# Chunk outputs of the linear-attention groups made seven steps behind their decays instead of eight

### Which function is being tuned?

```python
def gla_chunked(q, k, v, log_alpha, s0):
    b = jnp.cumsum(la, axis=2)
    q_dec = q * jnp.exp(b)
    k_dec = k * jnp.exp(-b)
    scores = jnp.where(causal, jnp.einsum('bnlhd,bnshd->bnhls', q_dec, k_dec), 0.0)
    o_intra = jnp.einsum('bnhls,bnshe->bnlhe', scores, v)
    u = jnp.einsum('bnlhd,bnlhe->bnhde', k_end, v)
    # s_{n+1} = d_n * s_n + u_n over all chunks
    s_final, s_prev = lax.scan(step, s0, (decay, u))
    o_inter = jnp.einsum('bnlhd,bnhde->bnlhe', q_dec, s_prev)
    return (o_intra + o_inter), s_final
# mlstm_chunked has the same shape, with a normaliser column and a division:
#    h = num / max(|den|, exp(-m_row))
# afterwards, for all heads:
#    y = head_rmsnorm(y_raw, head_norm_g) * gate
```

### Which lines change?

The constant LAG, the distance in steps between a chunk's decays and its outputs, goes from 8 to 7 in all four engines' loops. The first output chunk of group g moves from step 5g + 8 to step 5g + 7, which is the step right behind the scans, and the loop has 38 steps instead of 39.

```diff
 NG = 6
 NF = 5 * NG
-LAG = 8
+LAG = 7
 RING_AT = [0, 1, 2, 7]
```

### What does the profiler show before the change?

The page is one execution under the profiler, slowest core; times in us unless marked ns, Lnnn a source line. Parts: engine busy times, 40 slices in busy tenths (PEclk is TensorE's granted clock), DMA queues, the critical chain, the costliest instruction groups (busy, mean ns, idle before and its releaser), DMA issues.

```text
span 2604.7 us, 42817 instructions; the slowest of 8 cores (2579.4 to 2604.7 us)
## 1 busy us (share of the span) xinstructions
PE 2074.1 (80%) x14718; PEld 1186.4 (46%) x14718; DVE 1148.1 (44%) x1914; ACT 1049.7 (40%) x2034; POOL 381.6 (15%) x443
## 2 busy tenths in 40 slices
PE   4467348998864899999998816898886599999996
PEld 3132124564432566666654303465443256665543
DVE  5252665644462432432421476564455342352342
ACT  1253677744322422522521577674332331241231
POOL 0123411223220000000001241122322000000000
PEclk8679669999867899999999857899895799999998
DMA  8999466564114122432454209544410422233252
GB/s 204 226 119 132 62 71 76 62 69 48 22 17 146 69 94 81 146 130 81 146 119 94 21 1 95 76 59 50 50 18 17 153 98 82 82 130 131 102 189 81
DMA packets 173728, 237.44 MB, mean 91 GB/s; under 512 B 66192, under 2 KB 141008, under 8 KB 161232
## 3 DMA queue, kind: packets, MB, share of 16 engines
q0 software_dynamic: 141968, 87.25, 26.7%
q1 hardware_dynamic: 22192, 120.19, 13.6%
q10 hardware_dynamic: 9360, 27.26, 3.0%
HBM read 285.76 MB, written 60.82 MB: 133 GB/s over the span
## 4 chain that ended last, share of the span: by engine, by line
PE 68%; DVE 10%; issue 7%; ACT 7%; DMA 5%; POOL 2%; DVEq 1%; ACTq 0%; POOLq 0%; SPq 0%
PE psum L436 43%; PE psum L851 18%; DMA XT<-xs 2%; ACT BUF L1328 2%; DMA AW<-ada_w 2%; DVE IM L879 1%; PE psum L672 1%; DVE GSC L868 1%; ACT GRS L1328 1%; PE psum L706 1%; DMA ST<-x 1%; DVE IM L868 1%; DVE GPL L879 1%; DVE GZ L876 1%; DVE GKD L868 1%
## 5 line engine op out<-in xcount | busy, mean ns | idle before, releaser
L436 PE MATMUL psum<-H,RING 128*128 128x384 bf16 (+2 forms) x2816 | 481.5, 334 | 21.8 <-ACT H L1328 21.8
L436 PEld LDWEIGHTS psum<-H,RING 128*128 128x128 bf16 x2816 | 277.2, 99 | 221.5 <-issue 30.3
L851 PE MATMUL psum<-A1Y,RING 128*128 128x384 bf16 (+2 forms) x2112 | 359.3, 331 | 6.2 <-DVE XT L876 6.2
L876 DVE SCALAR_TENSOR_TENSOR XT<-psum,MOD,XT 128x384 f32<-128x384 f32 (+2 forms) x176 | 103.7, 625 | 509.1 <-PE psum L851 403.7
L1328 ACT ACTIVATE TM<-psum 128x384 f32<-128x384 f32 (+2 forms) x352 | 175.7, 500 | 300.2 <-PE psum L436 156.0
L851 PEld LDWEIGHTS psum<-A1Y,RING 128*128 128x128 bf16 x2112 | 206.2, 98 | 156.7 <-issue 11.5
L868 DVE TENSOR_TENSOR A1Y<-TM 128x384 bf16<-128x384 f32 (+2 forms) x264 | 149.6, 570 | 191.6 <-ACT TM L1328 190.8
L868 DVE TENSOR_TENSOR GSC<-psum,CB 128x1024 bf16<-128x1024 f32 x108 | 131.9, 1221 | 205.6 <-PE psum L652 122.4
L1328 ACT ACTIVATE H<-XT 128x384 bf16<-128x384 f32 (+2 forms) x88 | 42.4, 525 | 303.6 <-DVE XT L876 303.6
L436 PE MATMUL psum<-BUF,WO 128*128 128x384 bf16 (+2 forms) x704 | 128.6, 347 | 39.7 <-DVE XT L876 33.2
L851 PE MATMUL psum<-A1X,RING 128*128 128x384 bf16 (+2 forms) x704 | 121.7, 331 | 0.0
(11 more groups left out here) (218 smaller groups left out, 3302.2 us busy)
## 6 DMA issues: line engine op xcount, KB each, us to landing
RING<-w1s SPq DMA_DIRECT2D x48, 1024.0 KB, 5.0
RING<-w2s SPq DMA_DIRECT2D x48, 1024.0 KB, 5.0
AW<-ada_w POOLq DMA_DIRECT2D x24, 1024.0 KB, 16.5
w1s<-mlp_w POOLq DMA_DIRECT2D x16, 1024.0 KB, 51.3
w2s<-mlp_w POOLq DMA_DIRECT2D x16, 1024.0 KB, 14.2
XT<-xs ACTq DMA_DIRECT2D x5, 3072.0 KB, 25.9
xs<-XT ACTq DMA_DIRECT2D x3, 3072.0 KB, 11.8
ST<-x SPq DMA_DIRECT2D x16, 512.0 KB, 5.9
```

What stands on the lines that cost most here:

```text
L436: inst = e.matmul(out, lhsT=lhsT, rhs=rhs, start=(i == 0), stop=(i == len(pairs) - 1))
L851: inst = e.matmul(ps(b * 512, n), lhsT=v3(RING[i % NR], 256)[:, f % 16, kt * 128:(kt + 1) * 128], rhs=a1t(l, f, t0 - p0, n), start=(f == 0 ...
L876: return e.scalar_tensor_tensor(out=out, in0=in0, scalar=sc, in1=in1, op0=op0, op1=op1)
```

### How fast was the old version?

| | |
|---|---|
| median of 3 runs | 2597.93 us (2597.0 to 2604.41) |
| profiled execution | 2606.2 us, span of its slowest core 2604.7 us |
| TensorE busy | 2074.1 us (80%), 14718 matmuls |
| VectorE busy | 1148.1 us (44%) |
| ScalarE busy | 1049.7 us (40%) |
| GpSimd busy | 381.6 us (15%) |
| granted TensorE clock, all cores | 0.881 to 0.888 |

### Did it help?

The kernel needs nearly the same time, 0.42% less.

| | before | after |
|---|---|---|
| median | 2601.18 us | 2592.02 us |
| ratio | | 0.9958 (95% interval 0.995 to 0.9967) |
| profiled execution | 2606.2 us, span 2604.7 us | 2589.44 us, span 2587.9 us |
| TensorE busy | 2074.1 us | 2068.7 us |
| VectorE, ScalarE, GpSimd busy | 1148.1, 1049.7, 381.6 us | 1147.5, 1049.2, 382.3 us |

The medians hold disturbed executions too, which the ratio leaves out; by the ratio the change takes off 11 us. No engine runs fewer instructions (14718 matmuls in both profiles). What went away is waiting, and some time in which TensorE's clock was low.

The account below looks back on a forecast made before the run. It took outputs-only steps to be bound by a chain across four engines and projecting steps by TensorE; 9.9 us saved less 4 given back is 6 a layer, 12 in both, so 2586 us, range 2575 to 2597.

Parts of the forecast that it names:

- The outputs-only step: End of each layer's attention loop: a step with outputs only takes 9.9 us, TensorE busy about 6.4; one goes per layer.
- What the middle gives back: Steps that also project, bound by TensorE: the moved chunk's matmuls cost some 4 us a layer, leaving 6 us gained.
- The scans: Twelve group borders: gate projections hide the state scans, done 5.6 us before state outputs start; exposed wait near zero.
- The slower side of the prediction: Twelve group borders: scans or masks queued behind them hold TensorE 2 us each, 24 lost against 12 gained, 2610 us; slower 0.09.
- The 12 us of the prediction: Both attention loops: 9.9 - 4 = 6 us saved in each layer, 12 us in both.
- the first theory after the result: Attention loops: the gain is one outputs-only step per layer, scans are hidden, the middle gives a little back.

### Why was the prediction right?

**The main cause.** The time fell by 0.42%, 11 us, because the chunks of outputs take one place less at the expensive end of each layer's loop, where a step holds nothing else and lasts 9.9 us, and one more at its front, where a place costs nothing net. The middle of the loop gives 2 to 4 us a layer of that back. The stretch from the last key projections to the output projection went from 89.9 to 79.9 us in layer 0 and from 90.0 to 79.6 us in layer 1. With one step more of lag than before it was 98.6 and 98.2 us, and with seven steps in layer 1 alone it fell in layer 1 alone, to 79.6 us.

**The outputs-only step.** The prediction took 9.9 us for it, from two neighbouring squares on ScalarE. It measured 10.0 and 10.4 us. That such a step is a chain through four engines holds. TensorE is busy for 55.98 of the 90.19 us of the last stretch, at a granted clock of 0.65. The 6.4 us that the prediction gave it in one step is a little high: the window of that step has 5.71 us of 9.90, at half clock.

**What the middle gives back.** The prediction said 4 us a layer, the matmuls of one chunk at the better clock. The sum came out right, in part by luck, since the term hides three that are unlike. The chunk that comes into the middle is an mLSTM chunk, the one that leaves it is a GLA chunk, and the place that is added at the front, step 7, takes half a chunk. (Steps 7 to 15 below means the time from the first step that now holds outputs until all decays are made; steps 15 to 30 is the middle, with keys, queries, values and outputs in each step. Half clock is time at 1.2 GHz instead of 2.4.) Told apart by runs:

- Front: with a chunk more in them, steps 7 to 15 did not get longer (88.4 us before and 88.1 after in layer 0, 88.7 and 88.1 in layer 1). Two things cancel. At full clock the chunk cost 1.0 to 1.3 us (86.8 and 87.1 us before, on the one core without half clock, and 88.1 after). And the clock stays up in step 7, which fell from 12.0 to 10.1 us, while the one core without half clock had taken 10.4 us before. The prediction had no term for this clock. With the first group alone early, steps 7 to 15 were 2 us shorter, most of it by that clock, and the time was 0.9993, within the noise.
- A GLA chunk leaving the middle: with the three GLA groups early and the mLSTM groups not, steps 15 to 30 took 181.4 us on the two cores that spent 17.1 us of them at half clock, where the kernel before took 186.4 us with the same 17.1 us. That is 5 us a layer, and the kernel took 0.9969 of the time before, though its loop had no step fewer.
- An mLSTM chunk coming in: cores with 20.5 us of half clock took 183 us without it and 190 us with it, so 7 to 7.5 us.

An output chunk thus costs nothing in step 7 (where it has two tiles), about 2 us in a step with decays, 5 us in a later step if it is GLA, 7 us if it is mLSTM, and 10 us at the end. The mLSTM chunk costs more than the 4 us of its matmuls. One reason shows in the traces: the next query projection waits for a bank of PSUM, which the matmuls write to, that VectorE's gating of the chunk before frees. How much of the 7 us this is was not measured. After the change, in layer 1:

```profile
1824.46 0.40 PE L603 MATMUL psum<-CB,KC 128*128 128x128 bf16 x4
...
1826.53 1.89 PE L436 MATMUL psum<-BUF,WB0q 128*128 128x512 bf16 x8 [1.67 <-DVE GZ L876]
```

At the same time at half clock the middle gives back 2 to 4 us a layer (189.0 us against 186.4 with 17.1 us of half clock, 190.1 against 188.2 with 20.5, 192.9 against 189.4 with 23.9), at most the 4 us of the prediction.

**The scans.** The prediction said that the gate projections hide them and that the wait is near zero. That holds. The output matmuls started 2.1 to 8.9 us after the scans were done, and in neither trace did any instruction wait for them. With each scan run twice, 61 us more on VectorE, the kernel of seven steps took 1.0026 and that of eight steps 1.005 of the time before. If the scans had set the start of the outputs, the former would have taken 1.019. Single scans are hidden, but not by much: with doubled ones TensorE waited for them at six of the twelve borders. The slower side of the prediction, 2 us lost at each of twelve borders, did not come.

**Why 11 us and not 14.** Ten us a layer at the end less some 3 us in the middle makes 14 us. The mean of the eight cores did fall by about that: 2576.3 us after, against 2590.7 to 2594.0 us for the kernel before in three later comparisons. The 12 us of the prediction met the measured 11 us in part by luck, since it had no term for what follows. Two things stand between. The middle depends on how often the clock falls to half in it, which differs between cores and executions: layer 0's steps 15 to 30 after the change took from 185.3 us with 10.2 us of half clock to 196.4 us with 30.7 us. Two stretches of the windows, steps 15 to 21 and 21 to 30 of layer 0, after the change, on the best core for it and on the worst:

```profile
509.06:574.81 65.75, 59.12 (x668) 37.96 (x673) 28.88 (x31) 31.20 (x61) 18.86 (x26) 1.00 0.66 79
574.81:694.37 119.56, 97.91 (x951) 58.24 (x960) 61.66 (x103) 47.18 (x99) 33.90 (x50) 0.96 0.28 37
```

```profile
510.54:582.27 71.73, 64.11 (x678) 40.67 (x675) 28.89 (x31) 31.75 (x61) 18.90 (x26) 0.93 0.62 62
582.27:706.94 124.67, 103.97 (x962) 59.42 (x959) 61.65 (x103) 47.26 (x99) 33.96 (x50) 0.92 0.36 42
```

Same instructions, 11 us apart. And the metric is the slowest of eight cores: over the executions that the ratio counts it lay 12 us above the mean of the cores (2588.4 and 2576.3 us), and with the kernel before, in those comparisons, 9 to 10 us (2603.6 and 2594.0, 2599.5 and 2590.7, 2600.5 and 2591.7). This wider spread takes some 3 us of the gain. It was 11.5 to 12 us also with the GLA groups alone early, and with seven steps in layer 1 alone. Why it is wider was not tested. The Trainium skill, TensorE: Matmul & The Clock Gate, section "What's actually happening", says that the gate's window runs freely and does not start with the kernel, so that the point where the clock changes varies from run to run. The spread between cores with one instruction stream agrees with that; what makes one core luckier than another no run here shows.

That the first theory after the result, the end of the loop alone, was too simple was shown by the kernel with only the GLA groups early, which won 8 us without a shorter end. Its interval (0.9954 to 0.9983) and that of the change (0.995 to 0.9967) overlap, so what the mLSTM groups add by coming a step earlier too is not settled by the times; the traces give 10 us less at the end and 7 us more in the middle, in each layer.

### What carries over to other kernels?

In a software pipeline written out by steps, price a unit of work by the step that it lands in, not by its busy time: here a chunk of outputs cost 0 to 10 us. Where a step that had idle time on TensorE gets the work, look at the clock too: part of the price can come back through it. A shorter distance between stages pays when the new front place lies in idle time of the limiting engine and the dropped last place is a chain through several engines. Check the spare behind the stage that it moves up to; the trace of the kernel before shows it already, if the distance from the producer's end to the next step's first use is read at each border. Read it also to the next instruction on the producer's own engine, which here was nearer.

### What was not expected?

- Added work made a stretch shorter. Step 7 of layer 1 got an output chunk, and the value projections after it went from 3.49 to 1.95 us, since TensorE's clock no longer fell there. Half clock fell into this step in 49 of 56 cases without outputs in it and in 2 of 72 with them.
- One core's half-clock time moves a stretch of 190 us by 11 us (185.3 to 196.4 us) with the same instructions, as much as the whole gain. Profiles of one execution each can't be compared by a stretch like this without their clocks beside them.
- Doubling the scans cost 13 us even where no output waits for them, since masks of the next step queue behind them on VectorE, which had been idle for only 2.0 to 9.9 us there.
